# Reordering the prologue of a transformer block: x loaded first, modulation by feature halves, two projection chunks interleaved

## The diff under test

- x is loaded ahead of `w_ada`, on the queue of SP; the small vectors are issued by ScalarE. The order of the `w_ada` pieces is 2, 0, then weight chunks 0 and 1, then 3, 1.
- x is scaled by its norm on ScalarE instead of VectorE. Piece 2 of the modulation, before multiplied on ScalarE and added on GpSimd, is done on VectorE like the others.
- The modulation is finished for features 0 to 511 first (pieces 2 and 0). The blocks of `hn` go in the order features 0 to 511 of both token halves, then features 512 to 1023 of both. The steps of pieces 3 and 1 stand between the subtractions of the first eight blocks.
- Multiplying with the modulation (`val4`) moves to ScalarE, beside the rounding; all subtractions of `hn` are on VectorE and none on GpSimd.
- For each block TensorE multiplies chunks 0 and 1 (six matmuls), into four PSUM banks. Before, it did chunk 0 so, and chunk 1 afterwards.
- The eight sums for the later row vectors stand behind chunks 2 to 9 instead of chunks 0 to 7.

```diff
-        HN_V = [2, 5, 8, 11, 14]
-        HN_P = [n for n in range(2 * KC) if n not in HN_V]
-        HN0 = len(HN_P)
-
-        def wait_hn(eng, n):
-
-            if n in HN_V:
-                eng.wait_ge(Z["s_hnv"], HN_V.index(n) + 1)
-            else:
-                eng.wait_ge(Z["s_hn"], HN_P.index(n) + 1)
+        BLOCKS = [(hf, 4 * kh + k) for kh in range(2) for hf in range(2) for k in range(4)]
+        XB = (4, 5, 7)
+        HN0 = 1
...
-            def vec(lo, n, src):
-                sp.dma_start(vecs[lo:lo + n, :], src).then_inc(Z["s_vec"], 16)
-
-            vec(C_COND, 8, c.rearrange("a (j p) -> (a j) p", p=P))
-            vec(C_BADA, 16, b_ada[0:1, 0:2 * D].rearrange("a (j p) -> (a j) p", p=P))
-            vec(C_GPRE, 8, g_pre_mix.rearrange("a (j p) -> (a j) p", p=P))
-            vec(C_BGATE, 16, b_gate.rearrange("a (j p) -> (a j) p", p=P))
-            vec(C_LB0, 8, lb_logits.rearrange("a (j p) -> (a j) p", p=P))
-            vec(C_NG, 4, hg_norm_g.rearrange("a (j p) -> (a j) p", p=P))
-            vec(C_PS, 4, pool_scale.rearrange("a (j p) -> (a j) p", p=P))
-
+            for t in range(NT):
+                sp.dma_start(xt[:, t], xv[t]).then_inc(Z["s_x" if t < 4 else "s_x2"], 16)
 
             def ada(piece):
                 slot = 2 * (piece % 2)
@@ -311,11 +296,11 @@
                         continue
                     if piece >= 4:
 
-                        sp.wait_ge(Z["s_acc"], piece - 3 if piece < 6 else piece - 2)
+                        sp.wait_ge(Z["s_acc"], {4: 2, 5: 4}.get(piece, piece - 1))
                     sp.dma_start(adab[:, slot + k], src).then_inc(s_ada[slot + k], 16)
 
-            for piece in range(4):
-                ada(piece)
+            ada(2)
+            ada(0)
 
             def chunk(cn, slot, top, bottom, wait=True):
                 if wait:
@@ -328,6 +313,8 @@
 
             chunk_of(winv, 0, 0, W_IN_ORDER[0], False)
             chunk_of(winv, 1, 1, W_IN_ORDER[0] + 1, False)
+            ada(3)
+            ada(1)
...
-            for t in range(NT):
-                act.dma_start(xt[:, t], xv[t]).then_inc(Z["s_x"], 16)
+            def vec(lo, n, src):
+                act.dma_start(vecs[lo:lo + n, :], src).then_inc(Z["s_vec"], 16)
+
+            vec(C_COND, 8, c.rearrange("a (j p) -> (a j) p", p=P))
+            vec(C_BADA, 16, b_ada[0:1, 0:2 * D].rearrange("a (j p) -> (a j) p", p=P))
+            vec(C_GPRE, 8, g_pre_mix.rearrange("a (j p) -> (a j) p", p=P))
+            vec(C_BGATE, 16, b_gate.rearrange("a (j p) -> (a j) p", p=P))
+            vec(C_LB0, 8, lb_logits.rearrange("a (j p) -> (a j) p", p=P))
+            vec(C_NG, 4, hg_norm_g.rearrange("a (j p) -> (a j) p", p=P))
+            vec(C_PS, 4, pool_scale.rearrange("a (j p) -> (a j) p", p=P))
+
 
             act.wait_ge(Z["s_cols"], 1)
             do(small[:, 8:16], cols[:, C_COND:C_COND + 8], ACT.Silu).then_inc(Z["s_cond"], 1)
-
-            act.wait_ge(Z["s_x"], 16 * NT)
+            act.wait_ge(Z["s_lbx"], 1)
+            do(small[:, 40:48], small[:, 40:48], ACT.Exp).then_inc(Z["s_lbx"], 1)
+
             act.wait_ge(Z["s_const"], 1)
             for t in range(NT):
+                if t % 4 == 0:
+                    act.wait_ge(Z["s_x2" if t else "s_x"], 16 * 4)
                 if t:
                     act.wait_ge(Z["s_ssq"], t)
                 do(win2[:], xt[:, t], ACT.Square, accum_out=small[:, 16 + t:17 + t]).then_inc(Z["s_ssq"], 1)
             act.wait_ge(Z["s_ssq"], NT)
             do(small[:, 24:32], small[:, 16:24], ACT.Sqrt, scale=1.0 / D, bias=eps).then_inc(Z["s_cond"], 1)
-
-            act.wait_ge(s_ada[4], 32)
-            for k in range(8):
-                row = adab2[:, k // 4, k % 4, :]
-                do(row, row, ACT.Copy, scale=small[:, 8 + k:9 + k]).then_inc(Z["s_scaled"], 1)
-
-            act.wait_ge(Z["s_lbx"], 1)
-            do(small[:, 40:48], small[:, 40:48], ACT.Exp).then_inc(Z["s_lbx"], 1)
+            act.wait_ge(Z["s_scaled"], 1)
+            for t in range(NT):
+                do(xt[:, t], xt[:, t], ACT.Copy, scale=small[:, 48 + t:49 + t]).then_inc(Z["s_xs"], 1)
+
             def round_chunk(cn, slot, per_slot):
 
                 act.wait_ge(Z[f"s_raw{slot}"], 32 * per_slot)
@@ -518,8 +513,13 @@
             round_chunk(0, 0, 1)
             round_chunk(1, 1, 1)
 
-            for n in range(16):
-                hf, k = divmod(n, KC)
+            for n, (hf, k) in enumerate(BLOCKS):
+                act.wait_ge(Z["s_modc"], 1 + k // 4)
+                act.wait_ge(Z["s_xT"], n + 1)
+                if n >= 4:
+                    act.wait_ge(Z["s_hnv"], n - 3)
+                do(val4[:, n % 4], A[XB[n % 3]][:, :], ACT.Identity, scale=small[:, 104 + k:105 + k],
+                   bias=small[:, 72 + k:73 + k]).then_inc(Z["s_val"], 1)
                 act.wait_ge(Z["s_val"], n + 1)
                 do(hnh[:, k, bass.ts(hf, HALF)], val4[:, n % 4], ACT.Copy).then_inc(Z["s_hh"], 1)
...
-                if cn < 8:
-                    row_vectors(cn + 1)
+                if 2 <= cn <= 9:
+                    row_vectors(cn - 1)
...
-            for piece, (name, count) in enumerate((("s_acc", 1), ("s_acc", 2), ("s_accp", 1), ("s_acc", 3))):
-                pe.wait_ge(Z[name], count)
-                for j in range(4 * piece, 4 * piece + 4):
-                    last = mm(A[6][:, j:j + 1], acc0[:, piece, (j % 4) * P:(j % 4 + 1) * P], ones[:, 0:1], True, True)
-            last.then_inc(Z["s_vecT"], 1)
-
-
-            XB = (4, 5, 7)
-
             def turn_xn(n):
-                hf, k = divmod(n, KC)
+                hf, k = BLOCKS[n]
                 if n >= 3:
                     pe.wait_ge(Z["s_val"], n - 2)
                 for q in range(4):
                     last = nc.tensor.transpose(A[XB[n % 3]][:, q * P:(q + 1) * P], xt[:, 4 * hf + q, k * P:(k + 1) * P], ident[:, :])
                 last.then_inc(Z["s_xT"], 1)
 
+            def modulation(kh):
+
+                pe.wait_ge(Z["s_acc"], 2 + 2 * kh)
+                if kh:
+                    pe.wait_ge(Z["s_modc"], 1)
+                for piece in (kh, 2 + kh):
+                    for j in range(4 * piece, 4 * piece + 4):
+                        last = mm(A[6][:, j:j + 1], acc0[:, piece, (j % 4) * P:(j % 4 + 1) * P], ones[:, 0:1], True, True)
+                last.then_inc(Z["s_vecT"], 1)
+
             pe.wait_ge(Z["s_cols"], 1)
-            pe.wait_ge(Z["s_xs"], NT)
-            for n in range(KC + 2):
+            pe.wait_ge(Z["s_xs"], 4)
+            for n in range(3):
                 turn_xn(n)
+            modulation(0)
 
             def chunk_groups(cn, slot, free):
 
@@ -886,25 +888,28 @@
                     pass
 
 
-            pe.wait_ge(Z["s_lo"], 1)
-            for n in range(2 * KC):
-                hf, k = divmod(n, KC)
-                wait_hn(pe, n)
-                for i, (l, r) in enumerate(((wh, hnh), (wh, hnl), (wl, hnh))):
-                    last = mm(A[hf][:, :], l[:, 0, k, :], r[:, k, hf * HALF:(hf + 1) * HALF], k == 0 and i == 0, k == KC - 1 and i == 2)
-                if n + KC + 2 < 2 * KC:
-                    turn_xn(n + KC + 2)
-            last.then_inc(Z["s_mm"], 1)
-            for cn in range(8):
-                if cn:
-                    chunk(cn, cn % 2, cn - 1 if cn >= 2 else None)
-                pe.wait_ge(Z["s_acc"], 4 + cn)
-                if cn:
-                    pe.wait_ge(Z["s_rowc"], cn)
-                else:
-                    pe.wait_ge(Z["s_modc"], 1)
-                mm(A[6][0:1, :], ones[:, 0:1], acc1[:, cn % 2, :], True, True).then_inc(Z["s_adam"], 1)
-            with pe.Fori(8 // 2, 16 // 2) as pair:
+            pe.wait_ge(Z["s_lo"], 2)
+            pe.wait_ge(Z["s_xs"], NT)
+            for n, (hf, k) in enumerate(BLOCKS):
+                pe.wait_ge(Z["s_hnv"], n + 1)
+                for cn in range(2):
+                    for i, (l, r) in enumerate(((wh, hnh), (wh, hnl), (wl, hnh))):
+                        last = mm(A[2 * cn + hf][:, :], l[:, cn, k, :], r[:, k, hf * HALF:(hf + 1) * HALF], k == 0 and i == 0, k == KC - 1 and i == 2)
+                    if n == 2 * KC - 1:
+                        last.then_inc(Z["s_mm"], 1)
+                if n + 3 < 2 * KC:
+                    turn_xn(n + 3)
+                if n == 6:
+                    modulation(1)
+            pe.wait_ge(Z["s_modc"], 2)
+            for cn in range(2, 10):
+                chunk(cn, cn % 2, cn - 1)
+                p = cn - 2
+                pe.wait_ge(Z["s_acc"], 5 + p)
+                if p:
+                    pe.wait_ge(Z["s_rowc"], p)
+                mm(A[6][0:1, :], ones[:, 0:1], acc1[:, p % 2, :], True, True).then_inc(Z["s_adam"], 1)
+            with pe.Fori(10 // 2, 16 // 2) as pair:
...
+            def ada_steps(dst, src, ready):
+
+                for k in range(8):
+                    if k % 4 == 0:
+                        dve.wait_ge(*ready(k // 4))
```

(139 more changed lines are left out.)

## The program it belongs to

```python
cond = silu(c)
ada = cond @ w_ada + b_ada
sh1, sc1, gt1, sh2, sc2, gt2 = split(ada, 6)
hn = rms_norm(h, g_pre_mix) * (1.0 + sc1) + sh1
proj = hn @ w_in
q, f, i, g, u = split(proj, [512, 1024, 1536, 2048])
```

## The kernel as it stood

| | |
|---|---|
| time, median of 3 runs | 1498.13 us (1495.29 to 1500.29) |
| profiled execution, its time | 1498.3 us |
| profiled execution, its span | 1496.3 us |
| TensorE matmuls busy | 1317.9 us, 88% |
| VectorE busy | 1016.2 us, 68% |
| ScalarE busy | 777.3 us, 52% |
| GpSimd busy | 287.9 us, 19% |
| mean granted TensorE clock | 0.95 |
| share of TensorE in the chain that ended last | 83% |

### One profiled run, no edit

One profiled execution on the slowest core, in us unless ns is written; L12 is line 12 of the kernel. 1 busy time (PEld: TensorE's weight loads), 2 busy tenths in 40 slices (PEclk: granted clock), 3 DMA queues, 4 the chain that ended last, 5 costly groups with the idle time before them and its releaser, 6 DMA issues.

```text
span 1496.3 us, 19296 instructions
## 1 busy us (share of the span) xinstructions
PE 1317.9 (88%) x6383; PEld 1097.1 (73%) x6383; DVE 1016.2 (68%) x1279; ACT 777.3 (52%) x929; POOL 287.9 (19%) x183
## 2 busy tenths in 40 slices
PE   1689999989999998998996599999999999999710
PEld 0567787778888886887885488888888888888610
DVE  6977662025655664345558498888888888888837
ACT  5311133334444543442334477878878877888432
POOL 1722222111111111343000111111111111110054
PEclk9999999999999998998998699999999999999855
DMA  9346311321221114562335699999999999999474
GB/s 365 141 141 212 108 54 43 112 78 55 82 68 63 63 64 145 186 224 89 127 113 214 218 398 410 413 413 416 412 415 411 417 408 417 413 414 404 154 285 171
DMA packets 121089, 349.14 MB, mean 233 GB/s; under 512 B 10374, under 2 KB 60614, under 8 KB 96476
## 3 DMA queue, kind: packets, MB, share of 16 engines
q1 hardware_dynamic: 104736, 289.37, 50.7%
q10 hardware_dynamic: 9404, 34.13, 5.7%
q0 software_dynamic: 6912, 25.17, 4.4%
HBM read 306.67 MB, written 41.96 MB: 233 GB/s over the span
## 4 chain that ended last, share of the span: by engine, by line
PE 83%; DVE 7%; DMA 3%; issue 3%; ACT 2%; POOL 1%; SPq 0%; POOLq 0%; ACTq 0%; DVEq 0%
PE bank L839 78%; PE bank L1141 2%; DVE acc L1286 1%; DMA adab<-in_w_ada_dram 1%; PE bank L1166 1%; DVE el L1733 1%; DMA y_d<-yy 1%; ACT gt L486 1%; DVE xt L1307 1%; DMA hn_d<-hn 1%; POOL yo L1942 1%; DMA xg<-hn_d,idxt 1%; DVE val L1336 0%; DMA Y<-y_d,dest 0%; PE bank L1058 0%
## 5 line engine op out<-in xcount | busy, mean ns | idle before, releaser
L1733 DVE TENSOR_TENSOR el<-raw,eh 128x2048 fp32r<-128x2048 f32 x192 | 430.8, 2286 | 35.4 <-ACT eh L486 35.4
L486 ACT ACTIVATE eh<-raw 128x2048 fp32r<-128x2048 f32 x192 | 356.6, 1910 | 6.0 <-PE bank L839 3.3
L839 PE MATMUL bank<-hnh,wh 128*128 128x512 f32 x576 | 230.6, 400 | 0.5
L839 PE MATMUL bank<-hnh,wl 128*128 128x512 f32 x576 | 228.7, 397 | 0.0
L839 PE MATMUL bank<-hnl,wh 128*128 128x512 f32 x576 | 227.9, 396 | 0.0
L839 PE MATMUL bank<-eh,xTh 128*128 128x512 f32 x512 | 208.0, 406 | 5.2 <-DVE el L1733 3.8
L839 PE MATMUL bank<-el,xTh 128*128 128x512 f32 x512 | 201.5, 394 | 0.0
L1847 POOL TENSOR_TENSOR wl<-raw,wh 128x1024 fp32r<-128x1024 f32 x44 | 109.8, 2497 | 431.7 <-ACT wh L486 431.7
L839 PE MATMUL bank<-eh,xTl 128*128 128x512 f32 x512 | 160.1, 394 | 0.0
L839 PEld LDWEIGHTS bank<-hnh,wh 128*128 128x128 f32 x576 | 109.0, 189 | 29.7 <-issue 8.0
L1905 POOL COPY idxc<-idxt 128x1 int32 x30 | 50.0, 1667 | 419.7 <-PE bank L1141 419.7
(11 more groups left out here) (276 smaller groups left out, 2126.8 us busy)
## 6 DMA issues: line engine op xcount, KB each, us to landing
raw<-in_w_exp_gate_dram SPq DMA_DIRECT2D x64, 1024.0 KB, 7.5
raw<-in_w_exp_up_dram SPq DMA_DIRECT2D x64, 1024.0 KB, 8.2
raw<-in_w_exp_down_dram SPq DMA_DIRECT2D x64, 1024.0 KB, 7.0
adab<-in_w_ada_dram SPq DMA_DIRECT2D x24, 1024.0 KB, 9.8
y_d<-yy ACTq DMA_DIRECT2D x32, 512.0 KB, 8.1
raw<-in_w_in_dram SPq DMA_DIRECT2D x40, 256.0 KB, 3.1
spill<-gt ACTq DMA_DIRECT2D x20, 512.0 KB, 2.9
raw<-in_w_gate_dram SPq DMA_DIRECT2D x32, 256.0 KB, 5.1
```

The lines of the kernel that those rows point to most:

```text
L486: return nc.scalar.activation(out_, in_, f, **kw)
L839: return nc.tensor.matmul(dst, l, r, start=start, stop=stop, **kw)
L1733: V.tensor_tensor(el[:, slot], raw6[:, slot], eh[:, HOME[slot]].bitcast(F32), ALU.subtract).then_inc(Z["s_plo"], 1)
```

## Expected

TensorE waits on VectorE and the loads until the first projection chunks run. Chunk 2 starts at 85.5 instead of 94.7 us, 9.2 earlier, less 2 for the clock: about 7 us gained, 1491 us, range 1485 to 1497.

## On the chip

Faster: a run takes 0.51% less time than it did.

| | before | after |
|---|---|---|
| median | 1497.51 us (1495.18 to 1500.29, 6 runs) | 1489.82 us (1489.41 to 1490.29, 6 runs) |
| ratio | | 0.9949, 95% interval 0.9936 to 0.9962 |
| span of the profiled execution | 1496.3 us | 1487.6 us |
| mean granted clock | 0.95 | 0.951 |

A forecast was written before the change was run, and what follows sets the result against it.

The forecast's parts named there:

- the whole path to chunk 2: From the first squares to chunk 2: its start moves from about 94.7 to 85.5 us, 9.2 us earlier.
- Start of TensorE: Prologue: squares, scaling, rounding, sixteen modulation steps, column matmuls and first block put TensorE's start at 45.3 us.
- column matmuls: Between the modulation's end at 40.4 us and TensorE's start at 45.3, together with the first block; no separate size given.
- The two stretched steps: Modulation on VectorE: two of sixteen steps from 23.6 us are stretched by GpSimd's two 2.77 us passes, ending at 40.4.
- The end of both chunks: Chunks 0 and 1: block 8 at 66.8 us, then eight blocks take 13.4 us, so both end at 80.2.
- The new idle stretch: Before chunk 2: both weight slots stay in use, so eviction, rounding and GpSimd's subtraction cost 5.3 us, until 85.5.
- The kernel before, at the same mark: Old kernel: chunk 1 ends, and chunk 2 can start, at about 94.7 us.
- Everything behind is on TensorE and shifts along.: From chunk 2 on: all later work is on TensorE and moves with the earlier start, about 7 us gained.
- The clock: After the new idle stretch: 2 us taken off the 9.2 us lead for a lower clock.
- The other side: Chunks 0 and 1: engine alternation costs another microsecond a block, clock stays low, ending at 1504 us; slower given 0.08.
- The load order: Start of the prologue: squares run from 11.3 to 20.8 us, 1.06 us and a read-out each.

## Review

### Why the time came out as predicted, and which steps of the sum missed

The prediction was 1491 us with a range from 1485 to 1497; 1489.8 us was measured, a gain of 7.7 us against about 7 forecast. Several of its steps missed and their errors cancelled, so that the close number is in part luck.

**The main cause of the gain.** The kernel before let TensorE stand for 5.1 us at 75.5-80.5 us, between projection chunks 0 and 1, because the sum for the first later row vector stood there and VectorE had not finished its piece. The granted clock was 0.50 by 80 us, and chunk 1 ran slowly at first. From the timelines of TensorE, VectorE and GpSimd before:

```profile
77.60 2.34 POOL L1847 TENSOR_TENSOR wl<-raw,wh 128x1024 fp32r<-128x1024 f32 x1 [5.00 <-ACT wh L486]
77.65 2.83 DVE L1288 SCALAR_TENSOR_TENSOR acc<-adab,small,acc 128x512 f32<-128x512 f32 x1
80.54 1.87 PE L839 MATMUL bank<-acc,ones 128*1 128x512 f32 x2 [5.08 <-DVE acc L1288]
82.34 0.80 PE L839 MATMUL bank<-hnh,wh 128*128 128x512 f32 x1
...
95.10 1.02 PE L839 MATMUL bank<-acc,ones 128*1 128x512 f32 x2
96.05 0.50 PE L839 MATMUL bank<-hnh,wh 128*128 128x512 f32 x1
```

The last step of the piece took 2.83 us beside a GpSimd pass, where others take 0.75, so by estimate about 2 of the 5.1 us come from the two running at once. The change moves these sums behind chunks 2 to 9. That placement alone, put into the kernel before, gave 1488.9 us, a gain of 8.7 us; the full change gave 7.7. With the full change but its sums one chunk earlier the time was 1494.8 us, a gain of 2.8 us. So the placement of the sums is sufficient for the whole gain, and most of the gain is lost without it. The prediction had seen the wait, but it drew the gain from the whole path to chunk 2 and gave the placement no term of its own.

**What became of the faster prologue.** It is real: TensorE's first projection matmul starts at 46.1 us instead of 61.6, and chunks 0 and 1 are both done at about 80.1 us; with the sums moved alone they are done at 86.7. But the lead of 6.6 us is only 0.7 us when chunk 2 ends (96.85 against 97.53 us). Of it 4.0 us go to an idle stretch of TensorE, in which chunk 0 is evicted from PSUM and the weights of chunk 2 are rounded and subtracted into its slot, and 1.8 us to the slow clock behind it (chunk 2 takes 96.85 - 84.15 = 12.7 us, against the 10.88 of a chunk at full clock, 86.76 - 75.88 between two evictions in the kernel with the sums moved alone). With half of chunk 1's matmuls kept back for that stretch TensorE did not stop, and the kernel took 1484.3 us, 5.5 less.

**Start of TensorE.** The prediction said 45.3 us and it was 46.09. The path was named rightly: squares, norm, sixteen modulation steps with two stretched by GpSimd, column matmuls, first block. The squares ran from 11.2 to 20.7 us and the scaling ended at 32.1, as forecast; the rounding behind it ended at 34.0 instead of 34.7. The term mis-sized was that of the column matmuls: for half the features there are two pieces, 3.57 us at 39.58 us, where each piece before took 1.87. VectorE's steps were done at 39.5 us, 0.9 us sooner than the 40.4 forecast, which gave half of it back (14 steps of 0.79 us and two of 2.73 from 23.6 us add up to 40.1).

```profile
39.58 3.57 PE L839 MATMUL bank<-ones,acc 128*128 128x1 f32 x16 [8.73 <-DVE acc L1291]
```

The two stretched steps were there: six steps took 8.79 us instead of six times 0.78, while GpSimd had two passes of together 5.09 us. This agrees with the Trainium skill, GPSIMD Engine Reference, section Key points, by which GpSimd shares its SBUF interfaces with VectorE and contends with instructions that have two SBUF inputs.

**The end of both chunks.** 80.2 us was forecast and about 80.1 was measured. VectorE paced the first half as said (16 steps and the subtractions without a gap from 45.3 to 62.0 us). Block 8 was ready at 66.6 us, against 66.8 forecast.

**The new idle stretch.** It was foreseen with its cause and sized at 5.3 us; it was 4.0. The forecast let the eviction begin when both chunks had ended. It began at 79.49 us, when chunk 0 was done and chunk 1 still had 0.64 us to go. The rest is that the steps are shorter than summed: GpSimd's pass took 2.46 us instead of 2.77, the two evictions 1.08 instead of 1.2, and the rounding began before the second eviction had ended. Chunk 2 started at 84.15 us instead of the 85.5 forecast.

**The kernel before, at the same mark.** The prediction put the start of its chunk 2 at 94.7 us. That comes out if all 28 matmuls of the stretch from 80 to 90 us belong to chunk 1 and the other 20 take 0.235 us each. But two of the 28 are the sum that had been waited for, and another sum stands ahead of chunk 2, at 95.10 us, so that chunk 2 starts at 96.05. This step missed by 1.35 us, in the direction that hides gain.

**"Everything behind is on TensorE and shifts along."** This step failed: the lead did not stay whole. At the end of chunk 2 the kernel was 10.3 us ahead (96.85 against 107.15 us). Two sums that the kernel before had already done were still to come, and a chunk with its sum takes 12.05 us against 10.88 without, 1.17 us each, 2.3 us together. At the transposes behind the sixteen chunks the lead is 8.0 us (247.59 against 255.55 us), and at 777 us it is still 7.9. The prediction had the whole lead shift along and gave the two sums no price.

**How the misses add up.** At the start of chunk 2 the traces have 96.05 - 84.15 = 11.9 us where 9.2 were forecast, 2.7 more. Of these 11.9 us 1.6 are gone at the end of chunk 2 (it took 12.7 us against 11.1 before) and 2.3 with the two sums, which leaves 8.0, where the sum of the prediction had 7.2. The 2.7 us too few and the 2.3 us left out nearly cancelled, and nothing in the prediction's reasoning made them do so.

**The clock.** 2 us were taken off and 1.8 were lost, so this term held. Busy time of PE, PEld, DVE, ACT and POOL by stretch, then granted clock, DMA share and GB/s:

```profile
84.00:86.00 2.00, 1.85 (x6) 1.51 (x7) 1.96 (x2) 0.00 (x0) 2.00 (x2) 0.70 0.23 63
86.00:88.00 2.00, 2.00 (x6) 1.54 (x5) 1.97 (x2) 0.00 (x0) 0.83 (x1) 0.50 0.69 201
88.00:90.00 2.00, 2.00 (x10) 1.65 (x9) 1.93 (x4) 0.00 (x0) 0.00 (x0) 0.95 0.03 6
```

The clock is at 0.50, the 1.2 GHz level, with work already running; matmuls stand 0.42 to 0.43 us apart until 88.0 us and 0.23 us apart from 88.3 us on. The kernel before lost as much after its own stop: its chunk 1 took 95.10 - 82.34 = 12.8 us. The Trainium skill, TensorE: Matmul & The Clock Gate, section What's actually happening, says that the throttled state is the default and that activity releases it; the trace agrees, 0.50 after 4.0 us of idle time and 1.00 again under matmuls.

**The other side.** The strongest way to a slower kernel, that the alternation of three engines costs a microsecond more for each block and the clock stays low through both chunks, did not happen: the blocks came 1.83 us apart in the second half, and the matmuls stood 0.23 us apart from 50.8 us until both chunks were done. The danger was real, though: with only chunk 0 multiplied in the loop, TensorE had less to do for each block, the clock was at 0.50 from 58 to 74 us, and the kernel took 1495.4 us. The 1504 us that the prediction named for this case were not worked out from terms.

**The load order** was in the forecast only through the early squares. With the old order, and the wait for x still split in two halves, the kernel took 1491.1 us, 1.3 us more. The intervals (0.9940 to 0.9972 against 0.9936 to 0.9962) do not tell this from nothing; in the traces TensorE's first projection matmul starts 1.2 us later.

### What to carry to other kernels

An in-order engine that is the bottleneck should not meet a side task's result before it must: when a reduction for later use makes TensorE wait, first move it one or two chunks down, which here took a few lines and gave as much as a rebuilt prologue. When two chunks of a two-slot ring are run together, see to it that they do not end together; keep work back from one of them to cover the refill of the other's slot. Count what moves behind the point at which you compare: a side task that is postponed is still to be paid, so a lead read at one mark is not the gain.

### What was not expected of the hardware

In the changed kernel matmuls were issued 0.42 to 0.43 us apart from 46.66 to 50.1 us and 0.23 us apart from 50.8 us on, yet the granted clock of these stretches (third figure from the end) is given as 1.00:

```profile
46.00:48.00 2.00, 1.91 (x5) 1.55 (x6) 1.93 (x4) 1.84 (x3) 0.00 (x0) 1.00 1.08 349
48.00:50.00 2.00, 2.00 (x8) 1.67 (x7) 1.93 (x4) 0.06 (x1) 0.00 (x0) 1.00 0.08 23
```

The same distance of 0.43 us stands at 86 to 88 us, where the record says 0.50. So the matmuls before the first recorded change of clock ran at the slow pace, and the clock figure of the profile did not show it. The distance of equal matmuls is the surer reading. The 16 small matmuls that sum the modulation over the partitions show it too: they took 3.57 us at 39.6 us and 1.84 us at 61.9 us. In the kernel with chunk 1 behind the loop, where the record says 0.50 at 62.4 us, they took 3.41 us there.
